# Gate products of the RWKV output moved into the last slot's levels, on eight cores

## The edit

The eight gate columns leave the place behind the fifth slot. In the fifth slot (`g == 4`) each of the levels 0 to 3 gets two: one between its two groups of 32 products, one behind the second. VectorE takes each half of the gate up in the same slot, behind the levels 2 and 4; the order of its two multiplications is exchanged. TensorE waits for these before it writes the right-hand sides into the same PSUM banks.

```diff
-AFTER_DVE = {... ("means", "maxima", "sums", "bonus_scaled"))}
+AFTER_DVE = {... ("means", "maxima", "sums", "bonus_scaled", "gated0", "gated1"))}

 # VectorE
+            def gated(h):
+                part = slice(4 * h, 4 * h + 4)
+                v.wait_ge(att_pe, AFTER_PE[f"gate{h}"])
+                v.wait_ge(att_pool, AFTER_POOL["bonus_gate"])
+                product = ps[:, 7 - h, 0:P].rearrange("p (c t) -> p c t", t=TO)
+                link(V.tensor_tensor(bonus_gate[:, part], bonus_gate[:, part], product, ALU.mult))
+                V.tensor_tensor(gain_gate[:, part], product, per_channel("lnx_w", 8, TO)[:, part], ALU.mult).then_inc(att_dve, 1)
...
                     attention(g, l)
+                    if g == 4 and l in (2, 4):
+                        gated(l // 2 - 1)
...
-            def gated(h):
...
-                V.tensor_tensor(gain_gate[:, part], product, per_channel("lnx_w", 8, TO)[:, part], ALU.mult)
-                link(V.tensor_tensor(bonus_gate[:, part], bonus_gate[:, part], product, ALU.mult))
-            gated(0)
             normed(0)
-            gated(1)
             normed(1)

 # TensorE
+            def gate_column(c):
+                if c == 0:
+                    pe.wait_ge(vt_copied, 10)
+                    pe.wait_ge(lin_ready, 2)
+                    pe.wait_ge(lora_in, 64)
+                for k in range(2):
+                    ins = mm(ps[:, 7 - c // 4, c % 4 * TO:(c % 4 + 1) * TO], gate_w[k][:, c], go[:, k], start=k == 0, stop=k == 1)
+                if c % 4 == 3:
+                    ins.then_inc(att_pe, 1)
...
                         by_head(ps[:, c // 4], TR[:, (l + 1) % LEVELS_HELD, c], Mc[:, c], c, x_ready)
                     attention(g, l)
+                    if g == 4 and l < 4:
+                        gate_column(2 * l)
...
                         by_head(ps[:, 4 + c // 4], Yc[:, c], MT[:, c], c, mt_mm)
+                    if g == 4 and l < 4:
+                        gate_column(2 * l + 1)
...
+                if g == 4:
+                    pe.wait_ge(att_dve, AFTER_DVE["gated1"])
...
             pe.wait_ge(y_dve, 2)
             mm(ps[:, 4, 0:256], centring, flat(yr), start=True, stop=True).then_inc(y_pe, 1)
-            pe.wait_ge(lin_ready, 2)
-            pe.wait_ge(lora_in, 64)
-            gate_products(0, 3)
             pe.wait_ge(y_act, 1)
             mm(ps[:, 5, 0:256], blockones, flat(ysq), start=True, stop=True).then_inc(y_pe, 1)
-            gate_products(3, 4).then_inc(att_pe, 1)
-            gate_products(4, 8).then_inc(att_pe, 1)
```

More of the change, by code:

```diff
@@ L93 @@
 OWN_PE = {step: n + 1 for n, step in enumerate(("x_turned0", "x_turned1", "mean", "turned0", "scores0", "spread", "spread1", "spread2", "spread3", "turned1", "scores1", "final_mean"))}
-AFTER_DVE = {step: n + 1 for n, step in enumerate(("means", "maxima", "sums", "bonus_scaled"))}
+AFTER_DVE = {step: n + 1 for n, step in enumerate(("means", "maxima", "sums", "bonus_scaled", "gated0", "gated1"))}
 AFTER_POOL = {step: n + 1 for n, step in enumerate(("rope_parts", "probs", "bonus", "values", "bonus_gate"))}
```

## The program it belongs to

```python
g = jax.nn.sigmoid(gl) @ g2                      # gl: 256 columns, g2: 256 x 1024
...                                              # two scans give ys
y = ys[0] + ys[1][:, ::-1]
mu = jnp.mean(y, axis=-1, keepdims=True)         # by head of 64
var = jnp.mean(jnp.square(y - mu), axis=-1, keepdims=True)
y = ((y - mu) * lax.rsqrt(var + GN_EPS)).reshape(B, S, RWKV_W)
y = y * lnx_w + lnx_b
...
return (y + bonus.reshape(B, S, RWKV_W)) * g
...
x = x + jnp.concatenate([y_rwkv, y_attn], axis=-1) @ w_out
```

## Where the time went without the edit

| | |
|---|---|
| time before, median of 3 | 1618.63 us (1615.76 to 1852.93) |
| profiled execution, its own time | 1615.64 us |
| its span, slowest core (core 7) | 1613.8 us |
| spans of the cores | 1601.6 to 1613.8 us |
| mean granted TensorE clock, by core | 0.928 to 0.936 |
| TensorE busy on core 7 | 1430.6 us (89%) |
| VectorE busy on core 7 | 917.0 us (57%) |
| ScalarE busy on core 7 | 657.8 us (41%) |

### One profiled run, no edit

One profiled execution on the slowest core, in us unless ns is written; L12 is line 12 of the kernel. 1 busy time (PEld: TensorE's weight loads), 2 busy tenths in 40 slices (PEclk: granted clock), 3 DMA queues, 4 the chain that ended last, 5 costly groups with the idle time before them and its releaser, 6 DMA issues.

```text
span 1613.8 us, 32640 instructions; the slowest of 8 cores (1601.6 to 1613.8 us)
## 1 busy us (share of the span) xinstructions
PE 1430.6 (89%) x14272; PEld 1188.7 (74%) x14272; DVE 917.0 (57%) x1358; ACT 657.8 (41%) x918; POOL 178.6 (11%) x189
## 2 busy tenths in 40 slices
PE   7999999999999999999999999999999887913323
PEld 6888888888888888888888888888678767400000
DVE  5556687666556556554545545586785544454342
ACT  4444654445555555544444444456543322200000
POOL 0000000220000000000000000000005521125331
PEclk9999999999999999999999999999998998855555
DMA  7866554666666666666668887783854165799997
GB/s 209 261 200 174 171 172 154 208 199 196 207 199 203 202 201 204 198 207 199 202 202 267 248 255 220 220 283 132 269 215 167 68 199 200 274 332 340 335 341 281
DMA packets 83375, 355.55 MB, mean 220 GB/s; under 512 B 9248, under 2 KB 9632, under 8 KB 70560
## 3 DMA queue, kind: packets, MB, share of 16 engines
q1 hardware_dynamic: 72720, 282.12, 55.6%
q0 software_dynamic: 9216, 67.11, 12.1%
q10 hardware_dynamic: 1296, 4.21, 0.8%
HBM read 353.15 MB, written 0.26 MB: 219 GB/s over the span
## 4 chain that ended last, share of the span: by engine, by line
PE 78%; DMA 11%; DVE 6%; issue 2%; ACT 2%; POOL 1%; SPq 0%; POOLq 0%; ACTq 0%; DVEq 0%
PE ps L1649 22%; PE ps L1651 21%; PE ps L1650 21%; DMA arena<-in_u_tab,arena 6%; DMA arena<-in_v_tab,arena 3%; PE ps L1967 3%; DMA wring<-in_w_in 2%; PE ps L1888 2%; DVE arena L1571 1%; PE ps L1647 1%; DVE sring L970 1%; POOL arena L953 1%; PE ps L1757 1%; PE ps L2121 1%; DVE arena L1429 1%
## 5 line engine op out<-in xcount | busy, mean ns | idle before, releaser
L970 DVE TENSOR_TENSOR sring<-wring,sring 128x1024 bf16<-128x1024 f32 x418 | 510.8, 1227 | 459.2 <-ACT sring L537 458.5
L537 ACT ACTIVATE sring<-wring 128x1024 bf16<-128x1024 f32 x418 | 438.3, 1052 | 389.1 <-PE ps L1651 367.7
L1649 PE MATMUL ps<-hbuf,sring 128*128 128x256 bf16 x2064 | 563.7, 273 | 2.8 <-DVE aux L1301 1.6
L1651 PE MATMUL ps<-hbuf,sring 128*128 128x256 bf16 x2064 | 563.4, 273 | 0.0
L1650 PE MATMUL ps<-hbuf,sring 128*128 128x256 bf16 x2064 | 563.4, 273 | 0.0
L1649 PE MATMUL ps<-arena,sring 128*128 128x256 bf16 x1280 | 348.9, 273 | 0.0
L1650 PE MATMUL ps<-arena,sring 128*128 128x256 bf16 x1280 | 348.9, 273 | 0.0
L1651 PE MATMUL ps<-arena,sring 128*128 128x256 bf16 x1280 | 348.9, 273 | 0.0
L1649 PEld LDWEIGHTS ps<-hbuf,sring 128*128 128x128 bf16 x2064 | 202.2, 98 | 44.1 <-issue 13.8
L1651 PEld LDWEIGHTS ps<-hbuf,sring 128*128 128x128 bf16 x2064 | 202.2, 98 | 23.6
L1650 PEld LDWEIGHTS ps<-hbuf,sring 128*128 128x128 bf16 x2064 | 202.3, 98 | 23.5
(11 more groups left out here) (422 smaller groups left out, 1113.4 us busy)
## 6 DMA issues: line engine op xcount, KB each, us to landing
wring<-in_w_in SPq DMA_DIRECT2D x136, 512.0 KB, 4.3
wring<-in_mlp_in SPq DMA_DIRECT2D x128, 512.0 KB, 4.3
wring<-in_mlp_out SPq DMA_DIRECT2D x128, 512.0 KB, 4.6
arena<-in_w_narrow SPq DMA_DIRECT2D x36, 512.0 KB, 6.8
wring<-in_w_out SPq DMA_DIRECT2D x32, 512.0 KB, 4.6
arena<-in_w_tail SPq DMA_DIRECT2D x11, 1024.0 KB, 7.1
wring<-in_w_tail SPq DMA_DIRECT2D x6, 1024.0 KB, 8.0
hbuf<-in_w_tail SPq DMA_DIRECT2D x6, 1024.0 KB, 10.5
```

The lines of the kernel that those rows point to most:

```text
L537: S_.activation(sv[:, n % RING, 0], wv[:, n % RING], ACT.Copy).then_inc(hi_done, 1)
L970: V.tensor_tensor(sv[:, n % RING, 1], wv[:, n % RING], sv[:, n % RING, 0], ALU.subtract).then_inc(lo_done, 1)
L1649: mm(out, sv[:, b % RING, 0, k], hi(kt)[:, at], start=first, stop=False)
L1651: ins = mm(out, sv[:, b % RING, 1, k], hi(kt)[:, at], start=False, stop=last)
```

## Forecast, written ahead of the run

TensorE and short hand-overs to VectorE were taken as the bound; +3.0 - 2.9 = 0.1 us on core 7 and +3.0 - 1.2 = +1.8 us on core 2 gave near +0.8 us: 1618.2 us, range 1612 to 1625.

## Measured

New time over old: 1.0052, so slower.

| | before | changed |
|---|---|---|
| median of 22 runs | 1618.99 us | 1629.22 us |
| profiled execution, slowest core's span | 1613.8 us | 1620.0 us |
| TensorE busy on the slowest core | 1430.6 us | 1440.4 us |
| VectorE busy on the slowest core | 917.0 us | 916.5 us |

The ratio is 1.0052, interval 1.0042 to 1.0062: slower by half a per cent, some 8 us, where "no difference, near +0.8 us" was forecast; the median of the changed kernel also lies above the range of 1612 to 1625 us. The ratio leaves out executions in which one die of the chip was disturbed; both medians hold a few.

A forecast was written before the change was run, and what follows sets the result against it.

The forecast's parts named there:

- The step that failed: Last slot's levels: a gate column takes 0.51 us at the full clock, about 0.37 us beyond the hidden wait.
- the strongest way to the other side: Levels at half clock after a gap: a column costs 0.86 us, eight over 6 us, ending at 1623 us; slower 0.02.
- The added work: Eight gate columns inside the last slot's levels: 8 x 0.37 = +3.0 us.
- The tail's gain: Behind the last slot, averaging and output products begin earlier: -2.9 us on core 7, about 1.2 us gain on core 2.
- VectorE's part: Last slot: VectorE's four short gate multiplications fit in its idle time between the levels and cost nothing.

## Afterwards

### Why the prediction was wrong

The prediction set the work that the columns add to the last slot against what leaves the tail, found them about equal, and forecast no difference. It was wrong: the kernel is slower, ratio 1.0052 (1.0042 to 1.0062).

- **The main cause is TensorE's clock in the last slot.** In these runs a core whose clock fell to half (0.50) ahead of the slot or in its first level was held there while gate columns stood between the products of the levels: on the profiled core 0 the levels took 26.65 us at a granted clock of 0.50 with TensorE busy all the time, on the seven others 16.37 to 16.95 us at 1.00. Idle time put ahead of the slot sets the two kernels apart: with the columns all eight cores stayed at 0.50 or 0.51 and took 26.95 to 27.20 us; without them all eight came back and took 14.55 to 15.38 us. With the columns added but the tail left alone four of eight cores were held, ratio 1.0065 (1.0050 to 1.0079); three of the four came in at the full clock and lost it in the first level. With the eight columns together in one place no core was at half throughout, and the ratio was 1.0014 (0.9982 to 1.0045).
- **The slowest of eight cores is the metric.** In 18 runs of the changed kernel 54 of 144 core readings have a mean clock of 0.925 or less, and these cores end 11 us later on average (1623.5 against 1612.5 us). Every run had at least one of them, and in 17 of 18 it was the slowest. On a core that isn't held the two stages that were changed come close to the forecast: on average of the seven such cores profiled, +1.6 us in the levels and -1.6 us in the tail against the kernel before. Their spans do not: 1612.7 against 1608.7 us, of which 2.1 us were there before the levels began, and the rest is unexplained.
- **The step that failed** is the one that priced every column at the full clock, 0.51 us, 0.37 of it exposed. (The 2.56 us behind this price passed at a granted clock of 0.87 on core 2; on core 0, at 1.00, the same twenty records took 2.31 us.) The half clock did stand in the prediction as the strongest way to the other side, with 1623 us, but only as a dearer column (0.86 us). What it left out is that at a clock of 0.50 the levels' own products took longer too (sixteen of them 1.97 in place of 1.15 us), and that with the columns between them the clock did not return in the slot: that is 26.65 - 16.4, some 10 us on such a core, where the dearer columns alone were put at over 6 in place of 3 us. Without columns, core 7 of the kernel before lost the clock inside its levels as well, in 2.04 us without work, and had it back some 3 us later (levels 16.77 us, clock 0.90).
- **The added work was sized somewhat high.** Eight columns inside the levels were put at +3.0 us; at the full clock the levels took 14.25 to 15.07 us before and 16.37 to 16.95 us after, +2.1 us between the shortest of each. Later half levels grew from 1.28 or 1.30 to 1.64 us, as priced; level 0 has longer waits for VectorE (0.54 and 0.75 us) and hid its columns. With the columns added and the tail untouched, core readings above 0.925 were 2.6 us later on average.
- **The tail's gain was right in kind.** What the output's normalisation saves without the columns was put at 1.2 us at the full clock and 2.9 us at half; centring to output product went from 5.50 to 4.75 us where the clock was full (0.75 us; 1.00 over the stretch on core 0 before and core 1 after), and from 8.6 to about 5.6 us on the cores that had it at half (3.0 us; 0.50 or 0.51 before, 0.50 to 0.53 after). What leaves the tail was real and small; it can't pay 11 us.
- **VectorE's part was right:** its gate multiplications were forecast to cost nothing, and the half level beside two of them took 1.64 us, as those without.

The profile's busy time did not tell a held clock from one that came back. On core 0 of the changed kernel TensorE was busy 26.65 of 26.65 us in the levels, and the clock stayed at 0.50. On core 7 of the kernel before it was busy 8.00 of 8.38 us from 1352.92 us on, and the clock went from 0.51 to 1.00 within them. A row that says busy did not say here that the clock would rise.

### What to carry to other kernels

Moving work into another engine's waits had a second price here beside its time: the mix that TensorE then ran. Where the clock was at half, thin products (four loads of 128x128 weights, 32 columns behind each) strewn through a stretch went with a clock that stayed at 0.50, so that half a level took 2.90 in place of 1.64 us, while behind the same products in one block it was back at 1.00 some 5 us later (core 2, from 1350 us). One such mix was run; how thin is too thin stays open. With a metric of the slowest of many cores, look at the granted clock of every core in that stretch, and ask what the change does to a core that is at half the clock, not to the average one.

### What the hardware showed that was not expected

- TensorE stayed at a granted clock of 0.50 for 26.65 us without an idle moment in the profile (and at 0.50 or 0.51 for up to 27.20 us with the idle time ahead, busy 26.69 to 26.97 us of it), when four loads of 128x128 float32 weights with 32 columns each stood between every sixteen small products, and was at 0.98 over the 7 us behind. Ahead of these levels it was at 0.51 for 7.50 us, busy throughout, without such columns. One product with 128x128 weights and 256 columns in the same places did not hold it (0.82 to 0.87 over the levels).
- With the columns interleaved a low clock stayed low (0.50 over the levels); by themselves they need not bring it about: they ran through the levels at 1.00 on seven of eight cores. Whether they help to bring it down isn't shown: with the columns added and the tail untouched three of eight cores lost the full clock in the first level, one of them ahead of its first column, and in the kernel before two of eight lost it inside the levels. With eight columns together six cores lost it within the block, and seven had 0.69 to 0.83 over the levels.
- What decides whether a core's clock falls wasn't tried. On core 0 the fall came behind a gap of 3.33 us in TensorE's work, ahead of the slot, for which the profile names no releaser. The length of the last gap alone doesn't decide it: core 6 of the changed kernel had one of 1.96 us there and kept the full clock (1.00 from 1333 us to the levels and over them), and three cores of the kernel with the columns added lost it in the first level with waits of 0.65 to 0.76 us.
